# History loads of the sample states moved into the prompt FFN loop, and staging columns spread

## The edit

The 14 history groups no longer stand ahead of block 0. A list of pending groups is worked off by `hist_step`, once in each pass of a prompt block's FFN loop: it transposes and copies the group that was loaded a pass earlier, and starts the load of the next one. Eleven groups are started in block 0 and three in block 1. The staging tile is `sqt[1]` in place of `sig[0]`. In `load_cols`, each of the five calls stages through 128 columns of its own in `gfin_bc` and has a semaphore of its own; the name by which the dependencies are tracked stays `"stage"`.

```diff
--- before.py
+++ after.py
@@ -299,10 +299,14 @@
     wtail = sb("wtail", [128, 8, 8], BF16)
     wple_sb = sb("wple_sb", [128, 2, D], BF16)
 
+    lc_n = [0]
+
     def load_cols(srcs, dst, dcol):
         r = 0
+        kq = lc_n[0]; lc_n[0] += 1
+        stage = gfin_bc[:, kq * 128:(kq + 1) * 128]
         for (ap, n) in srcs:
-            dma("sp", stage[r:r + n, :], ap, [], ["stage"], "stage")
+            dma("sp", stage[r:r + n, :], ap, [], ["stage"], ("stage", kq))
             r += n
         b = pbp.get()
         tr(pb[b][:, 0:r], stage[0:r, :], ident_f[0:r, 0:r], ["stage", "ident_f"], [pk(b)])
@@ -468,6 +472,36 @@
         pbp.put(b)
 
     pre_a = [False]
+
+    def _hg_dma(kind, ci):
+        stg = sqt[1]
+        if kind == 0:
+            dma("sp", stg[0:48, :], st_dn[:, ci * 512:(ci + 1) * 512], [], [("sqt", 1)], "hstage")
+        else:
+            dma("sp", stg[0:32, :], st_ffn[:, ci * 512:(ci + 1) * 512], [], [("sqt", 1)], "hstage")
+
+    def _hg_tr(kind, ci):
+        stg = sqt[1]
+        for k in range(4):
+            b = pbp.get()
+            if kind == 0:
+                tr(pb[b][:, 0:48], stg[0:48, k * 128:(k + 1) * 128], ident_f[0:48, 0:48], [("sqt", 1), "ident_f"], [pk(b)])
+                cp("dve", qhist_s[:, ci * 4 + k, :, :], pb[b][:, 0:48].rearrange("p (s j) -> p s j", j=3), [pk(b)], ["qhist_s"])
+            else:
+                tr(pb[b][:, 0:32], stg[0:32, k * 128:(k + 1) * 128], ident_f[0:32, 0:32], [("sqt", 1), "ident_f"], [pk(b)])
+                cp("dve", uhist_s[:, ci * 4 + k, :, :], pb[b][:, 0:32].rearrange("p (s j) -> p s j", j=2), [pk(b)], ["uhist_s"])
+            pbp.put(b)
+
+    hgroups = [(0, c3) for c3 in range(3)] + [(1, c11) for c11 in range(11)]
+    hpend = []
+
+    def hist_step():
+        if hpend:
+            _hg_tr(*hpend.pop(0))
+        if hgroups:
+            g = hgroups.pop(0)
+            _hg_dma(*g)
+            hpend.append(g)
 
     def do_block(blk):
         samp = blk == 4
@@ -947,6 +981,8 @@
                 for q4 in range(4):
                     cp("pool", ubp[ui][:, q4, 0:2], uhist[:, chunks[q4], :], ["uhist"], [(uk, "h")])
             s = wload()
+            if not samp and (hgroups or hpend):
+                hist_step()
             for q4 in range(4):
                 tt("pool", dgf[ui][:, q4, :, :], ident_b[:].unsqueeze(1).to_broadcast([128, 3, 128]),
                    fw3[:, :, chunks[q4]].unsqueeze(2).to_broadcast([128, 3, 128]), ALU.mult, ["ident_b", "fwT"], [("dgf", ui)])
@@ -966,6 +1002,8 @@
                     pfc.pop(0)()
             wrp.put(s)
             pfc.append(lambda i=i, ui=ui, chunks=chunks: fconv(i, ui, chunks))
+        while hpend:
+            _hg_tr(*hpend.pop(0))
         while pfc:
             pfc.pop(0)()
 
@@ -1062,24 +1100,10 @@
             tr_out(lambda c: upf_s[:, c, :], 44, 32,
                    lambda g0, n: dma("sp", o_ffn_s[:, g0 * 128:g0 * 128 + n], orow[0:32, 0:n], [("sig", 1)], [], "orow"))
 
-    for c3 in range(3):
-        dma("sp", sttile[0:48, :], st_dn[:, c3 * 512:(c3 + 1) * 512], [], [("sig", 0)], "sttile")
-        for k in range(4):
-            b = pbp.get()
-            tr(pb[b][:, 0:48], sttile[0:48, k * 128:(k + 1) * 128], ident_f[0:48, 0:48], [("sig", 0), "ident_f"], [pk(b)])
-            cp("dve", qhist_s[:, c3 * 4 + k, :, :], pb[b][:, 0:48].rearrange("p (s j) -> p s j", j=3), [pk(b)], ["qhist_s"])
-            pbp.put(b)
-    for c11 in range(11):
-        dma("sp", sttile[0:32, :], st_ffn[:, c11 * 512:(c11 + 1) * 512], [], [("sig", 0)], "sttile")
-        for k in range(4):
-            b = pbp.get()
-            tr(pb[b][:, 0:32], sttile[0:32, k * 128:(k + 1) * 128], ident_f[0:32, 0:32], [("sig", 0), "ident_f"], [pk(b)])
-            cp("dve", uhist_s[:, c11 * 4 + k, :, :], pb[b][:, 0:32].rearrange("p (s j) -> p s j", j=2), [pk(b)], ["uhist_s"])
-            pbp.put(b)
-
-
     for blk in range(5):
         if blk == 4:
+            while hgroups or hpend:
+                hist_step()
             P.barrier()
         import os
         if os.environ.get("MK_DBG"):
```

## The computation

```python
def _causal_dwconv(x, buf, w, b=None):
    K, C = w.shape
    xp = jnp.concatenate([buf.astype(x.dtype), x], axis=1)
    ...
    return y, xp[:, xp.shape[1] - (K - 1):]

def _layer(x, p, conf_buf, dn_buf, S, ffn_buf, ...):
    h = _rmsnorm(x, norm_mix_g)
    u = h @ w_in
    ...
    qkv_c, dn_buf_new = _causal_dwconv(qkv, dn_buf, dn_conv_w)
    ...
    x = x + jnp.concatenate([conf_out, o], axis=-1) @ w_out
    up, ffn_buf_new = _causal_dwconv(_rmsnorm(x, norm_ffn_g) @ w_up, ffn_buf, ffn_conv_w, ffn_conv_b)
    gate, val = jnp.split(up, 2, axis=-1)
    x = x + (jax.nn.silu(gate) * val) @ w_down
    x = x + (p @ w_ple) * jax.nn.sigmoid(x @ w_ple_gate)
```

## The kernel as it stood

| what | value |
|---|---|
| median of 3 runs | 2453.61 us (2448.38 to 2515.3) |
| the profiled execution's own time | 2447.16 us |
| its span on the slowest core | 2446.0 us (cores 2423.9 to 2446.0) |
| TensorE (PE) busy | 1643.0 us, 67% |
| VectorE (DVE) busy | 765.4 us, 31% |
| ScalarE (ACT) busy | 614.0 us, 25% |
| GpSimd (POOL) busy | 881.1 us, 36% |
| mean granted TensorE clock of that core | 0.841 of full speed |

### Its profile

How to read it: one execution, slowest core, us unless ns; L and a number is a source line. 1 busy time by engine, 2 the same in 40 slices (tenths; PEclk the granted TensorE clock), 3 DMA queues, 4 the chain that set the end, 5 groups by cost and what they waited for, 6 DMA issues and landing times.

```text
span 2446.0 us, 30559 instructions; the slowest of 8 cores (2423.9 to 2446.0 us)
## 1 busy us (share of the span) xinstructions
PE 1643.0 (67%) x9877; PEld 923.0 (38%) x9877; DVE 765.4 (31%) x1345; ACT 614.0 (25%) x1012; POOL 881.1 (36%) x1314
## 2 busy tenths in 40 slices
PE   1586559986765599777656996976569952532552
PEld 1244434432344344333443442435434422421531
DVE  2223442232144322412443324224433242132212
ACT  0234322222243221322422213224322120310110
POOL 1352216513522264146213731452237302631730
PEclk9998879998988799889787998986879985665676
DMA  2820109777201097771012976800148835313991
GB/s 42 128 45 1 18 1 121 100 134 125 35 1 18 6 132 102 132 125 18 1 18 30 118 113 127 125 1 1 18 57 110 118 76 98 50 55 93 140 168 44
DMA packets 228411, 173.88 MB, mean 71 GB/s; under 512 B 6298, under 2 KB 219795, under 8 KB 228240
## 3 DMA queue, kind: packets, MB, share of 16 engines
q0 software_dynamic: 209200, 140.61, 42.2%
q1 hardware_dynamic: 19056, 31.33, 4.0%
HBM read 297.73 MB, written 15.49 MB: 128 GB/s over the span
## 4 chain that ended last, share of the span: by engine, by line
PE 50%; DMA 13%; DVE 12%; POOL 10%; issue 9%; ACT 5%; SPq 0%; DVEq 0%; POOLq 0%; ACTq 0%
PE pb L206 47%; PE pb L209 3%; DMA wr<-w_in 3%; POOL coef L242 2%; POOL dgc L222 2%; ACT sqt L219 1%; DMA uniA<-st_S 1%; DVE xt L222 1%; DMA wr<-w_down 1%; DMA xt<-x_p 1%; DVE uniA L225 1%; DMA wr<-w_up 1%; DVE Rm L239 1%; POOL small L242 1%; POOL dgf L222 1%
## 5 line engine op out<-in xcount | busy, mean ns | idle before, releaser
L206 PE MATMUL pb<-hT,wr 128*128 128x512 bf16 (+1 forms) x2720 | 557.3, 366 | 68.6 <-DMA wr<-w_up 31.3
L206 PEld LDWEIGHTS pb<-hT,wr 128*128 128x128 bf16 x2720 | 263.6, 105 | 343.0 <-issue 99.7
L209 PE MATMUL pb<-ident_b,hb 128*128 128x128 bf16 x544 | 54.3, 260 | 249.6 <-DVE hb L230 218.4
L222 POOL TENSOR_TENSOR dgf<-ident_b,fwT 128x384 bf16<-128x384 bf16 x220 | 183.9, 836 | 24.2
L222 POOL TENSOR_TENSOR dgc<-ident_b,cwT 128x1024 bf16<-128x1024 bf16 x80 | 146.7, 1853 | 98.2 <-PE pb L206 98.1
L206 PE MATMUL pb<-wr,uniA 128*128 128x512 bf16 x748 | 168.4, 387 | 19.9 <-DMA wr<-w_down 15.3
L242 POOL TENSOR_TENSOR small<-small,mhalf 128x1 f32<-128x1 f32 x51 | 27.9, 548 | 376.9 <-DVE small L232 376.9
L209 PEld LDWEIGHTS pb<-ident_b,hb 128*128 128x128 bf16 x544 | 41.6, 116 | 274.0 <-issue 273.9
L206 PE MATMUL pb<-cbp,dgc 128*128 128x512 bf16 x496 | 126.3, 411 | 6.5 <-POOL dgc L222 6.4
L219 ACT ACTIVATE sqt<-xt 128x1024 bf16<-128x1024 f32 x51 | 53.9, 1058 | 300.0 <-DVE xt L222 183.4
L239 DVE CAST uniC<-pb 128x512 bf16<-128x512 f32 x88 | 60.8, 691 | 206.2 <-PE pb L206 206.2
(11 more groups left out here) (261 smaller groups left out, 2777.1 us busy)
## 6 DMA issues: line engine op xcount, KB each, us to landing
wr<-w_up POOLq DMA_DIRECT2D x110, 512.0 KB, 8.2
wr<-w_in POOLq DMA_DIRECT2D x20, 1024.0 KB, 12.6
wr<-w_down POOLq DMA_DIRECT2D x20, 1024.0 KB, 9.3
wr<-w_in POOLq DMA_DIRECT2D x20, 512.0 KB, 8.9
wr<-w_out POOLq DMA_DIRECT2D x10, 1024.0 KB, 8.2
wr<-w_pg POOLq DMA_DIRECT2D x10, 1024.0 KB, 10.1
xt<-x_p SPq DMA_DIRECT2D x16, 512.0 KB, 3.7
y_p<-xt SPq DMA_DIRECT2D x16, 512.0 KB, 2.7
```

What stands on the lines that cost most here:

```text
L206: P.op("pe", lambda e: e.matmul(out, lhsT=lhsT, rhs=rhs, start=start, stop=stop), reads=reads, writes=writes)
L209: P.op("pe", lambda e: e.transpose(out, in_, ident), reads=reads, writes=writes)
L222: P.op(eng, lambda e: e.tensor_tensor(out=out, in0=in0, in1=in1, op=op), reads=reads, writes=writes)
```

## On the chip

The edit saved 1.1% of the run time.

The changed kernel takes 2419.42 us (median; before, measured alongside: 2449.03 us). The ratio is 0.9891 with a 95% interval of 0.9868 to 0.9914, so the time fell by about 1.1%, or 2449.03 - 2419.42 = 29.6 us. The profiled execution after took 2420.44 us; its longest core spans 2419.4 us, the others from 2396.5 us. In some runs the cores of one die, or of both, show a lower granted clock and take several per cent longer; without those runs the mean span of the eight cores (median over the runs) is 2435.2 us for the kernel before, measured with the experiments, and 2405.7 us after, 29.5 us less.

The account below looks back on a forecast made before the run. One dependent chain at the start (five staging loads, 14 history groups, then the first x tile) was taken to bound the kernel. 2453.6 - 37.8 + 9.4 = 2425.2, set to 2424 us for transposes partly in waits; range 2408 to 2440.

Parts of the forecast that it names:

- The main cause: Start of the span: with the history groups out, the x load moves from 58.04 to about 20.20 us, 37.8 us gained.
- the price in the FFN loop: In TensorE's dense FFN stream: the 14 groups' transposes add 3 x 0.72 + 11 x 0.66 = 9.4 us.
- transposes that fall into waits: In the FFN loop: the added transposes partly fall into waits, so 2424 us is expected in place of 2425.2.
- The spread of the staging buffers: Five staging loads at the start: own columns and semaphores gain zero, as every load still writes the one name "stage".
- The 12.2 us: Staging loads at the start: 12.2 us of loads might be hidden if the spread worked, with the time near 2413.
- The strongest way to slower: FFN loop: history loads land in 12.6 us, TensorE waits 3.1 us for each of 14, ending at 2468; slower-by-over-2% chance 0.02.

## Afterwards

### Why the prediction was right

**The main cause: a serial chain of 14 small load groups no longer stands ahead of everything.** The prediction took the distance from the first history load (20.20 us) to the x load (58.04 us), 37.8 us, as gained. Measured over eight cores the x load was issued 37.4 us earlier and the first input-projection matmul started 35.1 us earlier; the 2.3 us between went into the x load itself, which took 6.5 us to land in place of 4.2 us. Without the histories altogether the kernel took 2412.15 us, 38.9 us less than the kernel before measured alongside (2451.03 us), and 35.8 us less by the mean span of the eight cores: this is the whole price of the groups in their old place. This chain was waiting rather than work: the first load took 4.07 us to land, most of the others 1.7 to 2.1 us, and the one staging tile could take the next load only after the four transposes had read it. In the profile of the kernel before:

```profile
33.73 1.84 DMA sig<-st_ffn
36.45 1.79 DMA sig<-st_ffn
39.10 1.74 DMA sig<-st_ffn
41.71 1.75 DMA sig<-st_ffn
```

These are lines of the chain of waits: a group every 2.7 us, of which 1.8 us is the load. The Trainium skill, in "DMA: Bandwidth & Descriptors", section "Anatomy of one DMA — SWDGE (gpsimd) path", puts a fixed cost of about 2.0 us on a transfer that GpSimd issues. These loads were issued by SyncE, for which that section gives no figure, and landed in 1.74 to 1.84 us.

**It was the chain and not the queue.** With the x loads alone moved ahead of the histories the kernel took 2453.44 us, ratio 1.0008 to before (0.9975 to 1.0040). The data was there by 27.65 us, but VectorE reached the norm at 70.22 us, behind the last history copy. Taking a load off a queue helps only when the engine that needs it is free to come to it.

**The step whose size was off: the price in the FFN loop.** The prediction charged 9.4 us, from the spans of four transposes ahead of block 0 (0.66 to 0.72 us), and took 1.2 us off for transposes that fall into waits. In the loop a group costs only 0.47 us, a pass of 9.99 us against 9.52 us. Of all groups only the first, in the second pass of block 0, met a wait, and only on four of the eight cores: behind it TensorE waited 0.81 to 3.59 us for `w_up` (0.17 us on a fifth). In the profile after, block 1, the chain reads:

```profile
834.37 9.61 PE pb L206 x44
843.98 0.36 PE pb L209 x4
844.34 9.61 PE pb L206 x44
```

So 14 x 0.47 = 6.6 us at most, of which 0.36 us a group is the transposes and the rest the matmul stream's break. With the loads kept in the loop and the transposes and copies left out the kernel took 2410.46 us, with passes of 9.50 us: the loads are free, the transposes are what is paid.

**Why the same transposes were cheaper there: the clock.** Four transposes of 32 rows in block 0 after the change, timeline of 372 to 388 us:

```profile
376.21 0.43 PE L209 MATMUL pb<-ident_f,sqt 32*128 32x32 f32 x4
```

Ahead of block 0, in the kernel before, such four spanned 0.66 us. They started 0.126 us apart there and start 0.062 us apart here, a factor of two. Here the granted clock is 1.00 (2.4 GHz) at every group on every core. There the profile has no record of the clock: on that core the first one starts at 96.66 us. But the first matmuls of block 0 (128x512), from 92.54 us on, start 0.427 us apart up to that moment and 0.216 us apart after it, again a factor of two, that of the two levels (1.2 and 2.4 GHz). So TensorE, busy for 3.35 of the 15 us from 45 to 60 us, ran at the lower level ahead of block 0, as far as these distances tell, and the prediction took its price from there.

**The sum.** The medians fell by 29.6 us (2449.03 to 2419.42), and 29.6 us had been forecast (2453.6 to 2424). That the two agree to a tenth is luck: the start gave 35.1 us and not 37.8, the loop took 6.6 us and not the 8.2 that were charged, and the errors went opposite ways. The time itself lies 4.6 us under the forecast because the kernel before measured 2449.03 us this time. The two measured terms give 35.1 - 6.6 = 28.5 us; the mean span of the eight cores fell by 29.5 us over the runs.

The profiled execution after the change was a longer one: the mean of its eight spans is 2408.6 us, 2.9 us above the 2405.7 us of the runs. In it 27.7 us of the 35.1 us were left behind block 0's FFN loop. Of the 7.4 us between, ten groups at 0.47 us are 4.7 us. Another 0.8 us went between the loop's first matmul and its first convolution matmul, where the first group and the wait for `w_up` stand. The other 1.9 us were lost ahead of the loop, where no history transpose runs: between the first output-projection matmul and the loop, cores 1, 2, 4 and 6 had a granted clock of 0.73 to 0.75 (a mix of the two levels) and took 103.8 to 104.2 us, the other four 0.81 and 100.5 to 100.6 us; before the change it was 0.79 and 100.9 to 101.6 us.

On one core the wait for `w_up` was followed by matmuls at a lower clock. Core 7 after, timeline:

```profile
348.35 5.30 PE L206 MATMUL pb<-hT,wr 128*128 128x512 bf16 x16 [3.59 <-DMA wr<-w_up]
...
356.08 3.62 PE L206 MATMUL pb<-hT,wr 128*128 128x512 bf16 x16
```

The same 16 matmuls take 5.30 us behind a wait of 3.59 us and 3.62 us later; the granted clock is 0.68 of full speed on average from 348.2 to 353.6 us, a mix of its two levels (1.2 and 2.4 GHz), and 1.00, the higher level, from 360 to 440 us. The wait is not the groups' doing: without any group in the kernel five cores have it (0.92 to 2.50 us), while in the kernel before one core has it (0.82 us). What makes it longer when block 0 starts earlier was not tried.

**The spread of the staging buffers counted as zero: right.** Alone in the kernel before it gave 2450.56 us, ratio 0.9997. Each group has its own columns and semaphore, but the loads still write one tracked name, so each waits for the transpose of the group ahead. With five names in the changed kernel the x loads were issued at 8.1 us in place of 19.0 us and the time was 2414.7 us, 4.7 us less (7.0 us by the mean span of the eight cores). The 12.2 us that the prediction would have allowed for it were too many: the four loads are hidden, but the x load, issued at 8.51 us, is used only at 18.23 us, where after the change it was issued at 19.57 us and used at 26.48 us.

**The strongest way to slower did not come.** It had the history loads land in 12.6 us, later than a pass. They landed in 2.0 to 7.1 us, 3.4 us at the median, so a load issued one pass (9.5 us) ahead was always there. The Trainium skill advises this order in "DMA: Bandwidth & Descriptors", section "Rules for kernel authors" (issue early, compute, wait late); the trace agrees, as the transposes in the loop have no idle time before them.

### What to carry to other kernels

Look in the chain of waits for a run of small loads through one staging tile, ahead of the first large work: its price is close to its length on the chain (here 37.8 us for 14 groups; without them the kernel took 38.9 us less), and it can be paid down to the engine time of the groups (0.47 us each) by issuing each load one loop pass before its use, where the engines are busy with something else. Moving only the load, or only the buffers, gives nothing as long as an in-order engine or a tracked name still strings the groups together. Price work that moves into a dense stream by the stream's pass with and without it, not by its span where the engine is mostly idle: there TensorE can run at the other clock level, here at half the pace.

### What the runs showed of the hardware that was not expected

- Float32 transposes of 32 rows started 0.062 us apart in the FFN loop at a granted clock of 1.00, and 0.126 us apart ahead of block 0, where the profile has no record of the clock and the first matmuls, too, run at half their later pace. Four of them took 0.36 us of the chain in the loop (0.47 us with the break), against spans of 0.66 to 0.72 us ahead of block 0.
- The first x load took longer the earlier it was issued. In the chains of the slowest cores it took 4.74 us when it followed the histories, 6.83 us right behind the `g_fin` broadcast, and 9.64 us when it was issued at 8.51 us, near the `wtail` and `w_ple` loads that GpSimd issues from 6.64 us on. Which of them slows it was not tried.
- In each pair of neighbouring cores (0 and 1, 2 and 3, and so on) one core is longer by 13 to 19 us in the profiled executions before and after, always the odd one there (2428.6 and 2446.0 us in cores 0 and 1 before). In the run without histories it was cores 2 and 6 in their pairs (2411.9 us against 2396.4 us for core 3, 2411.4 us against 2399.4 us for core 7). The cause was not tried.
